# One level of Strassen's algorithm for the values of layer 1's tiles 2 to 9, and the conditioning's products among the query and key units

## The edit

The value units of tiles 0 and 1 stay as they were, four units. The other eight tiles are taken in four pairs: a pair's 256 rows and the 1024x1024 weights are cut into 2x2 blocks, and seven block products (four products of TensorE each) with sums on VectorE replace eight. The weights' differences `T` and the rows' sums `S` are made on VectorE, some of them in place over `hT` and `qw`. The 40 conditioning steps are issued in units 10 to 39, one or two each; the loads of `ada_w` and of the chunks' weights are put in a new order, and the small preparations and lambda come after the pairs. The diff, cut to its core:

```diff
@@ -297,7 +297,7 @@
             self.n, self.chunk, self.t, self.kind, self.heads, self.which, self.part = n, chunk, t, kind, heads, which, part
             self.pos = TILE_ORDER[l].index(t)
             self.first = self.last = False
-            self.U = n + 60 * l
+            self.U = n + 72 * l
             self.R = n + 40 * l
             self.C = chunk + 6 * l
             self.par = n % 2
@@ -311,6 +311,8 @@
     for l, sections in enumerate([[("qk", 8, 0, TA), ("qk", 8, 0, TA), ("qk", 8, 1, TA), ("qk", 8, 1, TA), ("v", 0, 0, TA), ("v", 0, 0, TA)],
                                   [("kv", 4, 1, TA), ("qk", 8, 0, TX), ("qk", 8, 0, TX)]]):
         order = [(chunk, t) for chunk, section in enumerate(sections) for t in range(section[3])]
+        if l == 0:
+            order = [(chunk, t) for chunk, t in order if chunk < 4] + [(chunk, t) for chunk in (4, 5) for t in range(2)]
         if l:
             order = [(chunk, t) for t in TILE_ORDER[l] for chunk in range(2) if t < TX or chunk == 0] + [(2, t) for t in range(TX)]
         for chunk, t in order:
@@ -318,11 +320,29 @@
             UNIT[l].append(Unit(l, len(UNIT[l]), chunk, t, kind, heads, which, part_of(l, chunk)))
         for chunk in range(len(sections)):
             mine = [u for u in UNIT[l] if u.chunk == chunk]
-            mine[0].first = mine[-1].last = True
+            mine[0].first = True
+            mine[-1].last = mine[-1].kind != "v"
     BACK = [1, 2]
     STARTS = [{min(u.n for u in UNIT[l] if u.t == t): pos for pos, t in enumerate(TILE_ORDER[l])} for l in range(2)]
 
     FIRST_V = 40
+    COND_AT = {n: 10 + (n - 8) * 3 // 4 for n in range(8, 48)}
+    PASS_END = {p: COND_AT[8 * p + 7] for p in range(1, 6)}
+    PAIRS = [(2 * g, 2 * g + 1) for g in range(1, TA // 2)]
+    VA = Arena("vpair", after_qkv)
+    vT = VA("T", [P, 3, 4, HALF])
+    vS = VA("S", [P, 2, 2, 4, P])
+    vp = VA("p", [P, 3, HALF])
+    s_vc, s_vd = sem("s_vc"), sem("s_vd")
+    PLAIN = 44
+
+    def vd(g, n):
+
+        return 3 + 7 * g + min(g, 2) + n
+
+    def vs(g):
+
+        return 2 + g if g < 2 else vd(g - 2, 8)
 
     def load_ada(sp, n):
         l, p, k = n // 24, n // 8 % 3, n % 8
@@ -385,19 +405,16 @@
                 load_x(sp, l, t)
                 if t == 3:
                     load_qkv(sp, l, 1)
-            for chunk in (2, 3, 4):
-                load_qkv(sp, l, chunk)
-            for n in range(8, 11):
+            for n in range(8, 48):
                 load_ada(sp, n)
+                if n in (10, 23, 36):
+                    load_qkv(sp, l, {10: 2, 23: 3, 36: 4}[n])
             load_qkv(sp, l, 5)
-            for n in range(11, 48):
-                load_ada(sp, n)
-                if n == 28:
-                    sp.wait_ge(s_qev, 42)
-                    for par in range(2):
-                        sp.wait_ge(s_qst[par], 16 + 32 * 20)
-                if n >= 28 and n % 2 == 0 and (n - 28) // 2 < 8:
-                    load_head(sp, 0, (n - 28) // 2)
+            sp.wait_ge(s_qev, 42)
+            for par in range(2):
+                sp.wait_ge(s_qst[par], 16 + 32 * 20)
+            for part in range(8):
+                load_head(sp, 0, part)
             return
         for t in range(2):
             load_y(sp, t)
@@ -497,13 +514,51 @@
                 turn(1)
             if s >= BACK[l]:
                 turn_back(units[s - BACK[l]])
-            if u.kind == "v":
-                for n in range(8 + 2 * (s - FIRST_V), 10 + 2 * (s - FIRST_V)):
-                    pe_cond(pe, n)
-                if s == FIRST_V + 13:
+            if l == 0:
+                for n in range(8, 48):
+                    if COND_AT[n] == s:
+                        pe_cond(pe, n)
+                if s == PASS_END[3] + 4:
                     pe_columns(pe, 1)
         for u in units[-BACK[l]:]:
             turn_back(u)
+        if l == 0:
+            pe_value_pairs(pe)
+
+    def pe_value_pairs(pe):
+
+        def times(g, j, left, right):
+            for k in range(4):
+                ins = nc.tensor.matmul(psum[:, (7 * g + j) % 4, :], left(k), right(k), start=(k == 0), stop=(k == 3))
+            ins.then_inc(s_qacc, 1)
+
+        weight = lambda row, chunk: lambda k: qw[:, chunk, 4 * row + k]
+        T = lambda n: (lambda k: qw[:, 1, k]) if n == 1 else (lambda k: vT[:, n - 2, k])
+        pe.wait_ge(s_qaccfree, 46)
+        for g, (a, b) in enumerate(PAIRS):
+            rows = lambda t, half: lambda k: hT[:, 4 * half + k, t * P:(t + 1) * P]
+            S = lambda n: lambda k: vS[:, g % 2, n - 1, k]
+            pe.wait_ge(s_vd, vs(g))
+            if g:
+                pe.wait_ge(s_vd, vd(g - 1, 4))
+            times(g, 0, rows(a, 0), weight(0, 0))
+            if g:
+                pe.wait_ge(s_vd, vd(g - 1, 5))
+            times(g, 1, S(2), T(2))
+            if g:
+                pe.wait_ge(s_vd, vd(g - 1, 6))
+            times(g, 2, rows(a, 1), weight(1, 0))
+            if g:
+                pe.wait_ge(s_vd, vd(g - 1, 7))
+            times(g, 3, rows(b, 0), T(3))
+            pe.wait_ge(s_vc, g + 1)
+            times(g, 4, rows(b, 1), T(4))
+            pe.wait_ge(s_vd, vd(g, 1))
+            times(g, 5, S(1), T(1))
+            pe.wait_ge(s_vd, vd(g, 3))
+            times(g, 6, rows(a, 1), weight(1, 1))
+        pe.wait_ge(s_qacc, PLAIN + 7 * len(PAIRS))
+        pe.sem_inc(s_qwfree, 2)
 
     def act_small_loads(act, step):
 
@@ -634,20 +689,27 @@
             if l == 0:
                 if 12 <= s < FIRST_V:
                     act_small_loads(act, s - 12)
-                v = s - FIRST_V
-                for p, at in ((1, 6), (2, 10), (4, 18), (5, 21)):
-                    if v == at:
+                for p in (1, 2, 4, 5):
+                    if s == PASS_END[p] + 4:
                         act_put_mod(act, p)
-                if v == 20:
-                    act.wait_ge(s_lam, 1)
-                    nc.scalar.activation(lams[:, 2:4], lams[:, 0:2], ACT.Exp).then_inc(s_lam, 1)
         if l == 0:
+            act_value_pairs(act)
+            act.wait_ge(s_lam, 1)
+            nc.scalar.activation(lams[:, 2:4], lams[:, 0:2], ACT.Exp).then_inc(s_lam, 1)
             act.wait_ge(s_adaput, 256)
             for par in range(2):
                 act.wait_ge(s_qst[par], 16 + 32 * 20)
         else:
             for par in range(2):
                 act.wait_ge(s_pst[par], 16 * (TA // 2))
+
+    def act_value_pairs(act):
+
+        for g, (a, b) in enumerate(PAIRS):
+            act.wait_ge(s_qacc, PLAIN + 7 * g + 1)
+            if g:
+                act.wait_ge(s_vd, vd(g - 1, 2))
+            nc.scalar.activation(vp[:, 0], psum[:, 7 * g % 4, :], ACT.Copy).then_inc(s_vc, 1)
 
     def pool_rstd(pool, dst, src, half, ready, request):
 
@@ -835,16 +897,68 @@
             if 1 <= s <= len(units):
                 rotate(units[s - 1])
             if l == 0:
-                v = s - FIRST_V
-                for p, at in ((1, 5), (2, 9), (3, 13), (4, 17), (5, 21)):
-                    if v == at:
+                for p in range(1, 6):
+                    if s == PASS_END[p] + 2:
                         dve_cond(dve, p)
-                if v == 3:
-                    dve_small(dve)
-                if v == 15:
+                if s == PASS_END[3] + 6:
                     dve_columns(dve, 1)
-                if v == 21:
-                    dve_lambda(dve)
+        if l == 0:
+            dve_value_pairs(dve)
+            dve_small(dve)
+            dve_lambda(dve)
+
+    def dve_value_pairs(dve):
+
+        V_ = nc.vector
+        def sums(g):
+            a, b = PAIRS[g]
+            A11, A21, A22 = hT[:, 0:4, a * P:(a + 1) * P], hT[:, 0:4, b * P:(b + 1) * P], hT[:, 4:8, b * P:(b + 1) * P]
+            if g >= 2:
+                dve.wait_ge(s_qacc, PLAIN + 7 * (g - 2) + 5)
+                dve.wait_ge(s_vd, vd(g - 2, 3))
+            dvec.link(dve, V_.tensor_tensor(vS[:, g % 2, 0], A21, A22, ALU.add))
+            V_.tensor_tensor(vS[:, g % 2, 1], vS[:, g % 2, 0], A11, ALU.subtract)
+            dvec.link(dve, V_.tensor_tensor(A21, A11, A21, ALU.subtract))
+            dve.sem_inc(s_vd, 1)
+
+        B11, B21, B12, B22 = qw[:, 0, 0:4], qw[:, 0, 4:8], qw[:, 1, 0:4], qw[:, 1, 4:8]
+        T2, T3, T4 = vT[:, 0], vT[:, 1], vT[:, 2]
+        for part in range(2):
+            dve.wait_ge(s_qw[part], 48)
+        dvec.link(dve, V_.tensor_tensor(T3, B22, B12, ALU.subtract))
+        dvec.link(dve, V_.tensor_tensor(T2, T3, B11, ALU.add))
+        V_.tensor_tensor(T4, B21, T2, ALU.subtract)
+        dve.wait_ge(s_adaput, 256)
+        sums(0)
+        dve.wait_ge(s_qacc, 44)
+        V_.tensor_tensor(B12, B12, B11, ALU.subtract).then_inc(s_vd, 1)
+        sums(1)
+        for g, (a, b) in enumerate(PAIRS):
+            product = lambda j: psum[:, (7 * g + j) % 4, :]
+            A12 = hT[:, 4:8, a * P:(a + 1) * P]
+            dve.wait_ge(s_qacc, PLAIN + 7 * g + 2)
+            dve.wait_ge(s_vc, g + 1)
+            if g:
```

(20 more changed lines are left out.)

## The program it belongs to

```python
for i in range(DEPTH):
    sh1, sc1, g1, sh2, sc2, g2 = split(silu(c) @ ada_w[i] + ada_b[i], 6)       # the conditioning; the same for c_ctx
    h  = modulate(rmsnorm(x, norm1_g[i]), sh1, sc1)
    hc = modulate(rmsnorm(ctx, norm1_g[i]), sh1c, sc1c)
    q, k, v = split(u @ wqkv, 3)          # u = h and hc: 1280 rows, 1024 -> 3 x 1024 in the first layer
    q, k = rope(rmsnorm(q, q_g)), rope(rmsnorm(k, k_g))
    x = x + g1 * (attention(q, k, v) @ wo)
    ...
    x = x + g2 * experts(h2)
```

## The kernel as it stood

| | |
|---|---|
| median of 3 runs | 2979.05 us (2975.64 to 2979.9) |
| profiled execution, own time | 2977.91 us |
| its span | 2976.0 us |
| TensorE matmul busy | 2722.2 us (91%), 15193 instructions |
| VectorE busy | 1320.3 us (44%) |
| ScalarE busy | 769.4 us (26%) |
| `L461` (products of the front), both layers | 1376 records, 611.6 us |
| chain that ended last | TensorE 78%, of which `L461` 19% of the span; DMA 14%; VectorE 5% |

### One profiled run, no edit

The page is one execution under the profiler, slowest core; times in us unless marked ns, Lnnn a source line. Parts: engine busy times, 40 slices in busy tenths (PEclk is TensorE's granted clock), DMA queues, the critical chain, the costliest instruction groups (busy, mean ns, idle before and its releaser), DMA issues.

```text
span 2976.0 us, 38512 instructions
## 1 busy us (share of the span) xinstructions
PE 2722.2 (91%) x15193; PEld 1491.8 (50%) x15193; DVE 1320.3 (44%) x2419; ACT 769.4 (26%) x1709; POOL 608.9 (20%) x877
## 2 busy tenths in 40 slices
PE   6999999899998995999999969989999969988884
PEld 2444433799897553333333334458885534333331
DVE  3544400799996564111111156469994531111113
ACT  2211100577775101000000034146661100000001
POOL 2555400355554001000000025410000000000000
PEclk9999999999999996999999989989999979999997
DMA  6344468333422226999999864453324378999998
GB/s 252 114 103 141 148 239 282 84 77 69 91 54 107 109 89 277 386 375 426 397 426 390 361 235 145 134 142 60 70 44 188 141 296 343 389 427 422 418 412 331
DMA packets 199410, 684.31 MB, mean 230 GB/s; under 512 B 26688, under 2 KB 122096, under 8 KB 166208
## 3 DMA queue, kind: packets, MB, share of 16 engines
q1 hardware_dynamic: 101344, 583.01, 52.3%
q10 hardware_dynamic: 84896, 61.07, 6.5%
q0 software_dynamic: 12992, 37.77, 3.3%
HBM read 607.81 MB, written 83.43 MB: 232 GB/s over the span
## 4 chain that ended last, share of the span: by engine, by line
PE 78%; DMA 14%; DVE 5%; issue 1%; SPq 1%; ACT 1%; POOL 0%; ACTq 0%; POOLq 0%; DVEq 0%; PEldq 0%
PE psum L461 19%; PE psum L1876 14%; DMA moe_ring<-in_e_w 10%; PE psum L1399 8%; PE psum L1891 8%; PE psum L1048 5%; PE psum L997 5%; PE psum L1186 3%; PE psum L1173 3%; PE psum L1002 2%; PE psum L1214 2%; PE psum L428 1%; PE psum L1388 1%; PE psum L1853 1%; PE psum L2059 1%
## 5 line engine op out<-in xcount | busy, mean ns | idle before, releaser
L1876 PE MATMUL psum<-moe_ring,moe_xT 128*32 128x512 f32 (+2 forms) x3744 | 606.0, 610 | 42.2 <-DMA moe_ring<-in_e_w 40.0
L461 PE MATMUL psum<-qkv_w,act_hT 128*128 128x512 f32 x1376 | 611.6, 598 | 6.1 <-issue 3.1
L461 PEld LDWEIGHTS psum<-qkv_w,act_hT 128*128 128x128 f32 x1376 | 256.4, 191 | 313.5 <-issue 312.5
L1876 PEld LDWEIGHTS psum<-moe_ring,moe_xT 128*32 128x32 f32 (+2 forms) x3744 | 206.1, 124 | 411.2 <-issue 408.2
L1891 PE MATMUL psum<-moe_ring,moe_hT 128*32 128x512 f32 (+2 forms) x1872 | 300.1, 602 | 15.1 <-DMA moe_ring<-in_e_w 14.3
L1960 DVE TENSOR_TENSOR moe_hh<-psum,moe_sg 128x512 f32<-128x512 f32 x42 | 29.0, 691 | 608.7 <-PE psum L1876 608.7
L1399 PE MATMUL psum<-wo,out_oT 128*128 128x512 f32 x576 | 256.5, 600 | 1.9 <-DVEq L1456 1.5
L1928 ACT ACTIVATE moe_sg<-psum 128x512 f32<-128x512 f32 x42 | 25.1, 597 | 748.0 <-PE psum L1876 748.0
L1113 DVE TENSOR_REDUCE att_nmax<-psum 128x1 f32<-128x1280 f32 x144 | 201.8, 1401 | 26.2 <-PE psum L997 24.2
L997 PE MATMUL psum<-att_kT,att_q 128*128 128x512 f32 (+1 forms) x832 | 195.5, 370 | 9.8 <-ACTq L177 5.1
L1065 ACT ACTIVATE att_prob<-psum,att_nmax 128x1280 f32<-128x1280 f32 (+1 forms) x160 | 185.0, 1159 | 48.3 <-DVE att_nmax L1113 45.7
(11 more groups left out here) (261 smaller groups left out, 3293.7 us busy)
## 6 DMA issues: line engine op xcount, KB each, us to landing
moe_ring<-in_e_w SPq DMA_DIRECT2D x192, 2048.0 KB, 21.3
ada_w<-in_ada_w SPq DMA_DIRECT2D x48, 1024.0 KB, 6.5
qk_d<-qkv_stg ACTq DMA_DIRECT2D x112, 256.0 KB, 2.8
att_q<-qk_d SPq DMA_DIRECT2D x32, 640.0 KB, 11.7
att_q<-qk_d SPq DMA_DIRECT2D x64, 256.0 KB, 5.3
qkv_w<-in_a_wqkv SPq DMA_DIRECT2D x6, 2048.0 KB, 10.2
att_kT<-qk_d SPq DMA_DIRECT2D x32, 320.0 KB, 5.7
prep_y<-y_d SPq DMA_DIRECT2D x10, 1024.0 KB, 7.3
```

Source lines behind the costliest of these rows:

```text
L461: ins = nc.tensor.matmul(psum[:, u.par, :], hT[:, k, u.t * P:(u.t + 1) * P], qw[:, u.C % 2, k], start=(k == 0), stop=(k == KD - 1))
L1876: ins = nc.tensor.matmul(psum[part, bank, :], xT[:, 4 * half + k, part], ring[:, slot_of(CHUNK[l][r, half]), k, bank * DE:(bank + 1) * DE] ...
```

## Expected

TensorE was taken to set the pace around the change. The terms -13.7 + 3 + 2 + 2.7 gave -6 us, and with some additions hidden -8 us: 2971 us, range 2965 to 2977.

## On the chip

New time over old: 0.9983, so close to no change.

| | before | after |
|---|---|---|
| median of 20 runs | 2977.8 us (2974.13 to 2981.54) | 2972.19 us (2970.06 to 2981.35) |
| profiled execution, own time | 2977.91 us | 2973.38 us |
| its span | 2976.0 us | 2971.6 us |
| TensorE matmul busy, instructions | 2722.2 us, 15193 | 2710.5 us, 15161 |
| VectorE busy | 1320.3 us | 1358.0 us |

The ratio is 0.9983, 95% interval [0.9977, 0.9989]: faster by about 5 us. The median lies inside the predicted range, 1.2 us above its centre. The gain of 0.17% is not the outcome that was held likeliest (over 0.2%, 0.64) but the one within 0.2% (0.28); the interval reaches 0.23%.

A forecast was written before the change was run, and what follows sets the result against it.

The forecast's parts named there:

- The products saved: Value pairs on TensorE: 28 products of 0.86 us instead of 32 per pair; four pairs save 16 products, 13.7 us.
- The start of the pairs: First pair waits for the subtraction after the last plain value unit: 2048 elements a partition, estimated at 2.7 us.
- The moved conditioning: 40 conditioning steps moved to the query and key stage: their 40 us return there, plus additions of 3 and 2 us.
- 3 for single steps: Query and key units: steps mostly stand alone, so entry and exit are paid in 30 units instead of 20, about 3 us.
- 2 for VectorE's additions: Query and key units: four bias additions of 2.84 us on VectorE fall between units, together perhaps 2 us.
- of which 2 were to hide: Some of the additions should hide in the slack the conditioning brings, taking the sum from -6 to -8 us.
- The collision of the conditioning's 40 MB with the query and key stores: Query and key stage: each unit waits half a microsecond, 15 us in all, for 2986 us; slower given 0.08.
- The tail: Last value matmul to attention, 5.1 us: loses bias addition and store, gains last sum, small preparations and exponential; about equal.
- the predicted -8 us: Whole kernel: terms sum to -6 us, and with some additions hidden in the conditioning's slack, -8 us.

## Review

### Why the prediction was right in its total and wrong in its parts

**The main cause.** The change made the kernel 5.6 us faster by its medians (2972.19 us against 2977.8). In the traces it brings attention's first product with the values forward by 7.8 us (538.0 against 545.8), about half of it by the pairs and half by the moved conditioning. Four pairs of tiles take 96.1 us of TensorE instead of 109.9, but 9.7 us of these 13.8 were lost again at the start of the pairs; with plain value units in their place and all else as in the change, this product came 4.0 us later (542.0). The other 3.8 us are the shorter tail between the values and attention, with attention's first scores at the higher clock. With the start of the pairs repaired alone (the sums' buffer moved, and the first pair no longer held back for a weight difference that only its sixth product needs) the kernel took 2960.31 us, 0.9942 of the kernel before, interval [0.9928, 0.9956].

**The products saved, said to be 13.7 us: right.** 13.8 us, measured where the pairs run without a wait.

**The start of the pairs, said to cost 2.7 us: the step that failed.** It cost 9.7 us by the trace of the change: 7.13 us of waiting and 2.55 us of products at the lower clock. The prediction saw only the subtraction of the weights in place behind the last plain unit (estimated at 2.7 us, measured 2.29). It missed three things:
- VectorE's first row sums wait for the store of the conditioning's bias, whose rows their buffer overlays, and the subtraction stands behind the sums in VectorE's order: TensorE waited 7.13 us. With the sums in another buffer it waited 2.48 us.
- That store moves 16 KB, and by itself it is seen 1.0 us after its issue. It was seen after 8.1 us because the change also brought the loads of attention's first head together right ahead of it, 3.7 MB that held the DMA engines at a share of 1.0 from 410 to 424 us. With those loads after the store, TensorE's wait was again 2.48 us. The Trainium skill, "DMA: Bandwidth & Descriptors", section "Queues, rings and completion order", states that a DMA engine takes turns between the queues it has work for and that a transfer's semaphore increment lands only after every earlier write of that engine, on any queue; these numbers agree with it, and no run here separates the two rules.
- The wait also cost clock. TensorE had been busy without a gap; behind the 7.13 us the granted clock was 0.50 and eight records took 6.15 us instead of 3.60. Behind 2.48 us, with the buffer moved, it fell as well (5.37 us); without a wait it stayed at 1.00. The Trainium skill, "TensorE: Matmul & The Clock Gate", section "What's actually happening", says that the gate has two levels, 1.2 and 2.4 GHz; the windows of 0.50 and 1.00 agree.

**The moved conditioning, said to cost 5 us (3 for single steps, 2 for VectorE's additions), of which 2 were to hide: too dear.** No row of the kernel before stood behind the 3 us. With the 40 steps among the query and key units the first value unit starts 41.65 us later, where two steps took 2.03 us behind a value unit before, 40.6 us for all: 1.0 us more, and no more than the scatter of this mark, which lay between 387.60 and 388.68 us in the five kernels with the steps moved. No unit waited for VectorE: TensorE's waits in this stage were 0.9 us in all, for its own products. The steps in front of a unit's products lengthen it by 1 to 1.9 us and leave the chain through ScalarE, VectorE and GpSimd that much more time. The collision of the conditioning's 40 MB with the query and key stores, named as the strongest way to a slower kernel, did not come, although the DMA share of this stretch rose from 0.39 to 0.71.

**The tail, said to come out equal: it gained.** The wait before attention fell from 5.14 to 3.04 us. VectorE's work behind the last product is as long as it was (2.9 us from the last sum to the last of the small preparations, against 2.84 us for the bias addition), but the store of the bias, whose issue and landing filled the time from 528.93 to 531.13 us, is no longer behind it. Over the wait of 3.04 us the granted clock stayed at 1.00, and attention's first twelve records took 2.58 us instead of 4.49. The length of the wait does not decide that alone: behind the same 3.03 and 3.04 us, in the kernels with the sums' buffer moved and with the head's loads delayed, the clock fell within the twelve records, and they took 3.45 and 3.56 us. With plain values and the conditioning moved, attention's first product with the values came 3.8 us earlier than before, and the total was 2974.31 us, not clearly different from before (ratio interval [0.9984, 1.0002]).

**The sum.** Measured: -13.8 + 9.7 + 1.0 - 2.1 of wait = -5.2 us at attention's start (525.88 against 531.13), and -7.8 us once attention's first scores, the first twelve records at the higher clock, were done (538.0 against 545.8). The start of the pairs cost 7 us more than said; the conditioning cost 2 us less than the 3 left after the hiding, and the tail with the first scores gave 4.6 us that were put at nothing. These errors of opposite sign cancelled: the predicted -8 us was met at this point by luck. At the end 5.6 us were left, 0.17% by the ratio, where a gain of over 0.2% had been held likeliest (0.64).

**What is left open.** Of the 7.8 us, 5.6 arrived by the medians. In the two profiled executions the lead was still 7.4 us at the first expert product (1161.4 against 1168.8) and 4.2 us at the end of that stage (1695.2 against 1699.4). The 3.2 us lost in between are 0.8 us more of waiting for the experts' weights (8.7 us in all against 7.9) and 2.4 us of products at the lower clock behind two of these waits: 64 records each, 8.77 and 9.44 us against 7.07 and 8.77 at the same places. Whether the clock falls behind such a wait did not follow from its length: at the first of the two places it fell behind 1.99 us in the change and behind 2.09 us with the head's loads delayed, and stayed up behind 2.11 to 2.13 us in three other kernels. In the same way two kernels that reached this stage within 0.1 us of each other (the sums' buffer moved; the head's loads delayed) were 2.8 us further apart at its end, all of it in products at the lower clock (the first 32 records 15.52 and 16.97 us, 64 later ones 7.07 and 8.77 us). Their medians were 2963.85 and 2969.57 us, on two chips, and their ratios to the kernel before, 0.9951 [0.9935, 0.9966] and 0.9972 [0.9962, 0.9981], overlap. That the stream swallows the front's leads as a rule is refuted by the three kernels whose start was repaired in part or in whole, which kept most of theirs. With one profiled execution of each kernel, whether part of the 2 us is systematic is not settled.

### What to carry to other kernels

When work is rearranged so that one engine hands over to another, follow the first use of every new buffer back to the last reader of what it overlays: here a saving of 13.8 us lost 9.7 of them, more than half of it to a 16 KB store (4.65 us of waiting and 0.8 us of clock; the rest is the 2.48 us of the weight difference and the clock behind it). An operation that a later step needs should not stand in front of the first step, neither in the engine's order nor in the count its consumer waits for. And a wait on TensorE's path is priced with the clock behind it: 7.13 us of waiting cost 9.7. Behind waits of 2 to 3 us the clock fell in some executions and not in others, so such a price is uncertain by one to two microseconds.

### What the runs showed of the hardware

A store of 16 KB was seen 1.0 us after its issue with free DMA engines and 8.1 us after it behind 3.7 MB of loads from another queue. TensorE's granted clock fell to about half behind a wait of only 2.48 us (eight records of 128x512 took 5.37 us instead of 3.60), in two kernels alike. The length of a wait did not decide it alone: at one place among the experts the clock fell behind 1.99 and 2.09 us and stayed at 1.00 behind 2.11 us, and behind 3.04 us before attention it stayed at 1.00 for twelve records in the change and fell within them in the kernel with the head's loads delayed. The float32 subtraction of 2048 elements a partition took 2.29 us on VectorE, less than four times the 0.69 us of 512.
